# Forty product groups of the gate projection, cut into unequal parts between the steps of an attention window

## What was changed

The forty groups of a window keep their order, operands and banks. They are no longer given out as 8, 8, 8, 8, 8 but as 10, 9, 7, 7, 7. A part may now begin and end within a block. The wait for the bank stands ahead of the first group of a block, the signal that a block is full behind its eighth group, wherever in a part these fall. Blocks 1, 2, 3 and 4 so begin in parts 0, 1, 2 and 3 (numbered from 0). The programs of VectorE, ScalarE and GpSimd are as before.

```diff
+        PARTS = (0, 10, 19, 26, 33, 40)
+
         @block.tensor
         def _(pe):
             mm = nc.tensor.matmul
 
-            def gemm(i, pair, slot, b):
-                if b == 0:
-                    pe.wait_ge(ws.hi_ready.sem, ws.hi_ready.count(i + 1))
-                    pe.wait_ge(ws.lo_ready.sem, ws.lo_ready.count(i + 1))
-                if (due := S["psum_read"].count(i * NB + (b - 1))) is not None:
-                    pe.wait_ge(S["psum_read"].sem, due)
-                project_block(pg, ws, h_hi, h_lo, b_gemm[(slot + b) % 2], i, slot, b)
+            def gemm(i, pair, slot, part):
+
+
+                for group in range(PARTS[part], PARTS[part + 1]):
+                    b, k = group // KD, group % KD
+                    if group == 0:
+                        pe.wait_ge(ws.hi_ready.sem, ws.hi_ready.count(i + 1))
+                        pe.wait_ge(ws.lo_ready.sem, ws.lo_ready.count(i + 1))
+                    if k == 0 and (due := S["psum_read"].count(i * NB + (b - 1))) is not None:
+                        pe.wait_ge(S["psum_read"].sem, due)
+                    last = pg.split_matmul(b_gemm[(slot + b) % 2][:, :TB], ws.hi[slot][:, k], ws.lo[slot][:, k],
+                                           h_hi[:, k, b * TB:(b + 1) * TB], h_lo[:, k, b * TB:(b + 1) * TB], k == 0, k == KD - 1)
+                    if k == KD - 1:
+                        last.then_inc(ws.psum_full.sem, 1)
```

## The computation

```python
z = h @ w_in
q_a, k_a, v_a, r_a, g_a, q_b, k_b, v_b, gate_a, gate_b = _split(z, IN_SPLITS)
...
log_a = jax.nn.log_sigmoid((r_a @ w_gate_up + b_gate).astype(jnp.float32)) / GLA_TAU
o_a, S_new = gla_recurrence(q_a, k_a, v_a, log_a, S0)
o_a = rmsnorm(o_a, gla_norm).astype(h.dtype).reshape(B, L, GLA_V) * jax.nn.silu(g_a)
...
o_b = sink_attention(qb, band(k_b), band(v_b), rel, valid, sinks).reshape(B, L, SWA_Q)
...
merged = jax.nn.sigmoid(gate_a) * (o_a @ w_branch_a) + jax.nn.sigmoid(gate_b) * (o_b @ w_branch_b)
```

## Where the time went without the edit

| | before |
|---|---|
| median of 3 runs | 2971.69 us |
| profiled execution, its own time | 2969.94 us |
| its span in the profile | 2968.0 us |
| TensorE busy (matmuls) | 2817.2 us, 95% |
| VectorE busy | 1688.1 us, 57% |
| ScalarE busy | 1145.7 us, 39% |
| mean granted TensorE clock | 0.973 |

### Its profile

How to read it: one execution, slowest core, us unless ns; L and a number is a source line. 1 busy time by engine, 2 the same in 40 slices (tenths; PEclk the granted TensorE clock), 3 DMA queues, 4 the chain that set the end, 5 groups by cost and what they waited for, 6 DMA issues and landing times. The chain is left out here.

```text
span 2968.0 us, 45562 instructions
## 1 busy us (share of the span) xinstructions
PE 2817.2 (95%) x16342; PEld 2723.3 (92%) x16342; DVE 1688.1 (57%) x2688; ACT 1145.7 (39%) x2032; POOL 407.9 (14%) x570
## 2 busy tenths in 40 slices
PE   7999998999999968989969999999999979999997
PEld 7999997888888858989969999999999979999997
DVE  6111115666666646545567788778877754453443
ACT  6000003444444433234345455454555444343332
POOL 1555001111111102320000000000111110010101
PEclk9999998999999969999979999999999989999999
DMA  6777213333333255452435443544344436444342
GB/s 245 257 261 254 72 63 104 94 91 91 91 91 93 81 179 191 163 206 93 154 147 210 154 175 125 216 149 176 126 176 157 167 113 196 148 153 148 132 148 81
DMA packets 225842, 443.05 MB, mean 149 GB/s; under 512 B 23168, under 2 KB 179392, under 8 KB 211648
## 3 DMA queue, kind: packets, MB, share of 16 engines
q1 hardware_dynamic: 219408, 395.63, 39.0%
q0 software_dynamic: 6336, 46.14, 4.2%
HBM read 321.38 MB, written 121.48 MB: 149 GB/s over the span
## 5 line engine op out<-in xcount | busy, mean ns | idle before, releaser
L328 PE MATMUL bank<-x_hi_ffn,pair_hi_ffn 128*128 128x346 f32 (+1 forms) x1848 | 596.2, 323 | 9.6 <-DVE x_lo_ffn L315 5.1
L329 PE MATMUL bank<-x_hi_ffn,pair_lo_ffn 128*128 128x346 f32 (+1 forms) x1848 | 596.0, 322 | 0.0
L330 PE MATMUL bank<-x_lo_ffn,pair_hi_ffn 128*128 128x346 f32 (+1 forms) x1848 | 595.3, 322 | 0.0
L137 PE MATMUL bank<-h_hi_sb,w_hi_sb 128*128 128x416 f32 x1400 | 503.1, 359 | 17.3 <-DVE h_lo_sb L568 11.7
L139 PE MATMUL bank<-h_lo_sb,w_hi_sb 128*128 128x416 f32 x1400 | 493.3, 352 | 0.0
L138 PE MATMUL bank<-h_hi_sb,w_lo_sb 128*128 128x416 f32 x1400 | 492.2, 352 | 0.0
L257 ACT ACTIVATE pair_hi_ffn<-pair_raw 128x512 fp32r<-128x512 f32 x448 | 280.6, 627 | 272.7 <-PE bank L330 272.4
L328 PEld LDWEIGHTS bank<-x_hi_ffn,pair_hi_ffn 128*128 128x128 f32 x1848 | 350.8, 190 | 12.2 <-DVE x_lo_ffn L315 6.3
L261 DVE TENSOR_TENSOR pair_lo_ffn<-pair_raw,pair_hi_ffn 128x512 fp32r<-128x512 f32 x448 | 307.0, 689 | 81.0 <-ACT pair_hi_ffn L257 67.3
L329 PEld LDWEIGHTS bank<-x_hi_ffn,pair_lo_ffn 128*128 128x128 f32 x1848 | 349.6, 189 | 0.0
L330 PEld LDWEIGHTS bank<-x_lo_ffn,pair_hi_ffn 128*128 128x128 f32 x1848 | 349.4, 189 | 0.0
(11 more groups left out here) (284 smaller groups left out, 4242.5 us busy)
## 6 DMA issues: line engine op xcount, KB each, us to landing
pair_raw<-w_ffn_sums SPq DMA_DIRECT2D x64, 1024.0 KB, 6.7
pair_raw<-w_ffn_in SPq DMA_DIRECT2D x64, 768.0 KB, 4.5
z<-z_stage_sb SPq DMA_DIRECT2D x175, 208.0 KB, 1.9
w_raw_out<-w_ffn_out SPq DMA_DIRECT2D x60, 512.0 KB, 3.3
src_raw_out<-act SPq DMA_DIRECT2D x55, 416.0 KB, 4.3
x_pre<-w_ffn_in POOLq DMA_DIRECT2D x22, 1024.0 KB, 5.7
w_ffn_sums<-x_pre POOLq DMA_DIRECT2D x22, 1024.0 KB, 4.4
w_raw_sb<-w_in SPq DMA_DIRECT2D x35, 512.0 KB, 4.0
```

Of the source, the lines that this page charges most:

```text
L137: pe.matmul(out, w_hi, x_hi, start=first, stop=False)
L328: pe.matmul(out, w_hi, x_hi, start=k == 0 and q < 4, stop=False, skip_group_check=True)
L329: pe.matmul(out, w_lo, x_hi, start=False, stop=False, skip_group_check=True)
L330: last = pe.matmul(out, w_hi, x_lo, start=False, stop=k == 3, skip_group_check=True)
```

## Forecast, written ahead of the run

TensorE was taken to bound the kernel in the windows. Recovering 0.79 us a window less 0.37 given back nets 0.42, 6.7 us in all: 2965.0 us, 8 times in 10 between 2960.5 and 2969.5.

## On the chip

The edit hardly moved the run time (-0.31%).

The kernel went from 2971.69 us to 2962.85 us (medians of seven runs each, 2970.45 to 2974.2 and 2961.19 to 2963.75): 8.84 us faster, ratio 0.9969 with a 95% interval of 0.996 to 0.9979. The span of the profiled execution fell from 2968.0 to 2960.7 us.

What follows compares the result with a forecast made beforehand.

Steps and rivals of the forecast that it cites:

- TensorE idles in two places of a window: Ahead of the centred products 0.50 us a window, ahead of the first probability transposes 0.16 us: 8.0 and 2.6 us over 16.
- two more groups in part 0 remove the first: Two more groups ahead of the centred products take 1.14 us, more than the idle time, so that wait goes.
- What could be recovered: In each window, 0.79 us from the two TensorE waits: 0.56 and 0.23 us from start to start.
- What is given back: At group 16, TensorE waits some 0.35 to 0.4 us in every window for ScalarE's copy of block 0.
- The net of 0.42 us a window: In each window, 0.79 us recovered less 0.37 us given back: 0.42 us, 6.7 us in all.
- fourteen groups in place of sixteen: Between second scores and second transposes, 1.1 us less cover; VectorE's probabilities were ready almost 5 us early, so no new wait.
- The strongest way to end slower: Block 0's copy comes later: 1.2 us wait a window at group 16 instead of 0.37, 6.6 us net cost, 2978 us.

## Afterwards

### Why the prediction was right

The forecast was 2965.0 us between 2960.5 and 2969.5, faster by over 0.2% the likeliest outcome; 2962.85 us was measured. The direction, the two waits removed and the new wait were right. Two terms were too small. The windows gained 10.6 us where the forecast had 6.7, a miss of 3.9 us; that the time came within 2.15 us of the forecast is in part luck, since 1.8 us of the windows' gain did not reach the measured time.

**Main cause.** Before the change TensorE waited in every window behind the first eight groups, because the centred queries were not ready (in the window shown VectorE finished them at 914.76 us and their product started at 914.86), and again ahead of the transposes of the first half's probabilities, for VectorE's last step on these: 0.74 and 0.39 us a window, each with the slower first step behind it. With three groups moved ahead of the transposes, two of them ahead of the centred products, both waits are zero in the trace. A new wait of 0.45 us, at the first group of block 2 for the copy of block 0, takes part back. The net is 0.66 us (36.63 to 35.97 us a window), 10.6 us in 16 windows, against 8.84 us measured with an interval of about 6 to 12 us. That the moved groups themselves cost nothing is shown by the run with the same parts and the block copied out earlier, whose windows hold no wait.

**That TensorE idles in two places of a window, and that two more groups in part 0 remove the first.** Right. With 8 groups put back in part 0, and 11 in part 1, the wait ahead of the centred products came back (0.51 us in the idle column) and the kernel took 5.25 us less than before instead of 8.84. Those 5.25 us come from the other wait, ahead of the transposes, and from there being none for the copy of block 0 in that run.

**What could be recovered: 0.79 us a window (0.56 and 0.23).** Too small; it was 1.13 us. I took 0.28 to 0.29 us as the step from the last matmul of a part to the next product, read at another place of the window, ahead of the attention output's products. Without a wait the step to the centred products and to the transposes is 0.19 us. I also left out that the first step behind a wait is 0.06 to 0.10 us longer.

**What is given back: a wait of about 0.37 us at group 16, the first of block 2, for the copy of block 0, which ScalarE makes behind a softmax that slides with the key transposes (L1118).** Right in kind and near in size: 0.35 us from start to start, 0.45 with the slower step behind it. That it is a real loss is shown twice: with 9 and 10 groups in the first two parts, where no wait stood at group 16, the kernel took 15.28 us less than before, and with the parts of the change and the copy moved ahead of the softmax 17.92 us less. The Trainium skill, page "PSUM — Partial Sum Buffer", section "Engine vs sequencer instructions", says that ScalarE works strictly first in, first out and that matmuls start in program order; the trace agrees: the last matmul of block 0 started at 907.81 us, and the copy waited in ScalarE's order until 913.41.

**The net of 0.42 us a window, 6.7 us in all.** It was 0.66 us and 10.6 us by the windows; the missing 0.24 us is the under-sized recovery (0.34 us), less 0.08 to 0.10 us by which the wait at group 16 was larger.

**That fourteen groups in place of sixteen between the second scores and the second transposes expose no new wait.** Right: no idle time stands ahead of the transposes in the trace after, in either half.

**The strongest way to end slower, a wait of 1.2 us at group 16.** It did not come. A wait of that size did arise in one run, elsewhere: with part 0 at ten groups and part 1 cut to six, TensorE waited 1.46 us for the probabilities, and the kernel took 6.59 us more than before.

**What stays open.** The profiled pair gains less than its windows do. The windows begin 1.3 us later after the change (first product at 463.7 against 462.4 us), the branch merge behind them starts 9.8 us earlier (1105.0 to 1095.2 us), and the feed-forward part 7.2 us earlier (1536.0 to 1528.8). So 2.6 us went in the merge and the mix-out stage, whose programs the change does not touch. The granted clock goes with it. From the merge's first matmul to that of the feed-forward part its mean was 0.94 of full speed before and 0.93 after: read in steps of 1 us, the lower level (1.2 GHz) held for about 52 us in all before and about 57 us after, 3.4 us longer in each of two stretches, some 42 and 202 us behind the merge's start. An estimate from these figures: 5 us more at half speed lose about 2.5 us. All six kernels fall in these two groups. The stretch took 431.0, 431.3 and 430.6 us at 0.94 with 8 and 8, 8 and 11, and 9 and 10 groups in the first two parts. It took 433.6, 433.5 and 433.1 us at 0.93 with 10 and 9, 10 and 6, and 10 and 9 with the early copy. These are single profiled executions. No run shows why the clock was granted differently, nor where the 1.3 us come from by which the windows begin later.

### What to carry to other kernels

Filler work on an in-order engine should be sized by the slack at each wait, not in equal shares, and where it accumulates in PSUM its own waits move with it. A part that crosses into the next block brings that block's wait for a free bank along, and the engine that frees the bank may do so late in its own order although the data has long been there; put that copy where its engine idles. Here 9 and 10 groups, or the earlier copy, gained 15.28 and 17.92 us where the change gained 8.84. The Trainium skill, page "Perfetto Trace Analysis", section "Matmuls", wants independent groups to rotate through banks so that copying one out overlaps the next group's matmuls; the two banks here do so, and the trace shows that it also takes a copy in time: 5.6 us passed between the last matmul's start and the copy's.

### What the runs showed of the hardware

A wait costs more than its idle column says. Ahead of the centred products the column shows 0.50 us; from start to start against the unbroken step of 0.19 us it is 0.66 us, and with the slower step behind it 0.74 us. Ahead of the transposes it is 0.16 us against 0.39 us. The rule that followed in every one of the six kernels: take the distance of the starts on both sides of the wait, and subtract the same distances where nothing waits.
